# Rows that enter the projections unnormed, with their RMS factors applied when the banks are evacuated

### What does this kernel compute?

```python
def rms_norm(x, g):
    y = x * lax.rsqrt(jnp.mean(x * x, axis=-1, keepdims=True) + RMS_EPS)
    return y * g
...
h = rms_norm(x, norm_mix_g)                       # block 1
split_cols(h @ w_in)                              # q, k, v, forget, nsa, gates
...
for l in range(2):                                # block 2
    h = rms_norm_2(x, g_pre[l])
    q_h, f_h, i_h, z_h, q_a, k_a, v_a, z_a = split(h @ w_in_2[l])
    ...
    y = concat([o_h, o_a]) @ w_out_2[l]
    x = x + rms_norm_2(y, g_post[l])
```

### Which lines change?

The turned rows are no longer multiplied by their factor 1/rms. At the start the raw x is turned; in the layers x·g is. A token bank is multiplied by the factor of its partition in the evacuation. For feature banks the factors are laid along the tokens: two 128x128 diagonals of -2/rms (DVE), a product with a matrix of -0.5 (PE), and a copy to rs_rows (DVE). These banks are evacuated by VectorE, with that multiplication; before, ScalarE copied them. The squares and sums come later in each engine's order. Also, weight loads after the experts (load NARROW + 4 on) are sent as two halves, each with its own semaphore.

```diff
             def norm_turns(a):
+                pe.wait_ge((ld_x, ld_x1)[a], 16)
                 for k in range(KT):
-                    pe.wait_ge(norm_x, 2 * a + k // 4 + 1)
-                    m = turn128(norm_at(a, k), scr[:, a * D + k * P:a * D + (k + 1) * P])
+                    m = turn128(norm_at(a, k), x_tok[:, a * D + k * P:a * D + (k + 1) * P])
...
+            def factor_rows(n):
+                pe.wait_ge(norm_ms, TT + n + 1)
+                T.matmul(ps[:, 7, 0:S], minus_half[:, 0:1].to_broadcast([P, P]), rs_rows, start=True,
+                         stop=True).then_inc(rows_mm, 1)
...
+            def factor_diagonal(n):
+                dve.wait_ge(norm_rs, TT)
+                if n:
+                    dve.wait_ge(pre_rs, 2 * n)
+                c = 4 if n else 2
+                for a in range(TT):
+                    m = ts(rs_rows[:, a * P:(a + 1) * P], ident, stat[:, c + a:c + a + 1], -2.0, ALU.mult, ALU.mult)
+                m.then_inc(norm_ms, 1)
+
+            def factor_out(n):
+                dve.wait_ge(rows_mm, n + 1)
+                dv(V.tensor_copy(rs_rows, ps[:, 7, 0:S]))
...
-            def pre_scale(l, a):
+            def pre_rows(l, a):
                 dve.wait_ge(ld_pre, 16 * (l + 1))
-                dve.wait_ge(pre_rs, 2 * l + a + 1)
                 for h in range(2):
...
-                    V.scalar_tensor_tensor(scr[:, c], x_tok[:, c], stat[:, 4 + a:5 + a], g_row[:, h * 512:(h + 1) * 512],
-                                           ALU.mult, ALU.mult).then_inc(pre_x, 1)
+                    dve.wait_ge(x_new, 4 * (l + 1) + b + 1)
+                    tt(scr[:, c], x_tok[:, c], g_row[:, h * 512:(h + 1) * 512], ALU.mult).then_inc(pre_x, 1)
...  (VectorE, the gates; likewise za, f and q in the layers)
+                b, f = feature_at(T_GATE, t)
+                if f:
+                    c = (4 * ((t - T_GATE) // 4) + 2 * b) * S
+                    settle()
+                    dve.wait_ge(taken, t + 1)
+                    tt(gates[:, c:c + 512].rearrange("p (f t) -> p f t", f=2), ps[:, b, :].rearrange("p (f t) -> p f t", f=2),
+                       rs_rows.unsqueeze(1).to_broadcast([P, 2, S]), ALU.mult).then_inc(out_free[b], 1)
...  (VectorE, between the layers)
-                feed(2 * t1 + 2)
-                pre_sum(l + 1, 0)
+                pre_rows(l + 1, 0)
                 feed(2 * t1 + 3)
-                pre_scale(l + 1, 0)
-                feed(2 * t1 + 6)
                 pre_los(l + 1, 0, 0)
                 pre_los(l + 1, 0, 1)
+                feed(2 * t1 + 6)
                 y_part(l, 1, 0)
                 y_sum(l, 1)
                 y_part(l, 1, 1)
                 y_add(l, 1)
-                feed(2 * t1 + 7)
-                pre_sum(l + 1, 1)
+                pre_rows(l + 1, 1)
                 feed(2 * t1 + 8)
-                pre_scale(l + 1, 1)
-                feed(2 * t1 + 9)
                 for c in range(2):
                     pre_los(l + 1, 1, c)
+                pre_sum(l + 1, 0)
+                pre_sum(l + 1, 1)
+                feed(2 * t1 + 9)
...  (ScalarE, the start)
+            norm_his(0, 0)
+            feed(2)
+            norm_his(0, 1)
+            feed(6)
             norm_square(0)
-            feed(2)
-            norm_his(0, 0)
-            feed(4)
-            norm_his(0, 1)
             feed(8)
-            norm_square(1)
             norm_his(1, 0)
             norm_his(1, 1)
+            norm_square(1)
...  (ScalarE, between the layers)
                 feed(2 * t1 + 3)
-                pre_squares(l + 1, 0)
+                pre_his(l + 1, 0)
                 feed(2 * t1 + 6)
-                pre_his(l + 1, 0)
                 y_squares(l, 1)
                 feed(2 * t1 + 8)
+                pre_his(l + 1, 1)
+                pre_squares(l + 1, 0)
                 pre_squares(l + 1, 1)
                 feed(2 * t1 + 9)
-                pre_his(l + 1, 1)
```

More of the change, by code:

```diff
@@ L50 @@
 WIDE, NARROW = N_FIRST + RING, N_FIRST + 6 * N_EXP
+PARTED = NARROW + RING
 PRM = {}
@@ L181, in beside_block1 @@
 def beside_block1():
-    table = {3: [("lower", 0)], 5: [("fox_sums", 0)], 7: [("fox_norms", 0)], 9: [("fox_sums", 1), ("fox_q", 0)],
+    table = {3: [("lower", 0)], 4: [("factor_diagonal", 0), ("factor_rows", 0)], 5: [("fox_sums", 0)], 6: [("factor_out", 0)], 7: [("fox_norms", 0)], 9: [("fox_sums", 1), ("fox_q", 0)],
              11: [("forget", 0), ("fox_norms", 1)], 12: [("log_in", 0), ("nsa_gates", 0)], 13: [("fox_k", 0)],
@@ L201, in beside_layer @@
     b, j0 = T_L2 + L2_TAKES * l, L1_JOBS + SWA_PAIRS * l
-    table = {b + take: [(name, (l, i))] for take, name, i in (
-        (4, "rope", 0), (7, "swa_sides", 0), (8, "rope", 1), (9, "rope", 2), (10, "swa_sides", 1), (11, "swa_sides", 2))}
+    table = {b + take: [(name, l + 1 if name == "factor_out" else (l, i))] for take, name, i in (
+        (5, "factor_out", 0), (7, "swa_sides", 0), (8, "rope", 1), (9, "rope", 2), (10, "swa_sides", 1), (11, "swa_sides", 2))}
+    table[b + 4] = [("factor_diagonal", l + 1), ("factor_rows", l + 1), ("rope", (l, 0))]
     at_takes(table, [(j0 + i, tuple(b + take for take in takes)) for i, takes in enumerate(ATT_2)])
@@ L305, in build @@
         pick = sb("pick", 8, F32R)[:, :]
-        comb_r = sb("comb_r", 64, F32R)[:, :]
+        at_r = col()
+        rs_rows = sb("rs_rows", S)[:, :]
+        comb_r = sb("comb_r", 64, F32R, at_r)[:, :]
         assert col() <= 53200
@@ L377, in build @@
         dve_step, act_step, pool_step = sem("dve_step"), sem("act_step"), sem("pool_step")
-        norm_sq, norm_ms, norm_rs, norm_x, norm_T, norm_hi, norm_lo = (
+        norm_sq, norm_ms, norm_rs, rows_mm, norm_T, norm_hi, norm_lo = (
             sem("norm_" + n) for n in ("sq", "ms", "rs", "x", "T", "hi", "lo"))
@@ L430, in build @@
             ahead_of[load], last[s] = last.get(s), load
+        tails, tail_of = {}, {}
+        for s in (4, 5):
+            tails[s] = max(in_slot[load] for load in in_slot if slot_of(load) == s)
+        for load in range(PARTED, len(halves)):
+            s = 4 + load % 2
+            tails[s] += 1
+            tail_of[load] = (s, tails[s])
         def hi_of(p):
@@ L452, in landed @@
                 return ld_first, 16
+            if load in tail_of and part >= 2:
+                return slot_ld[tail_of[load][0]], 16 * tail_of[load][1]
             return slot_ld[slot_of(load)], 16 * in_slot[load]
@@ L582, in sp_program @@
                 before, s = ahead_of[load], slot_of(load)
+                if load in tail_of:
+                    for h in range(2):
+                        for p in pieces:
+                            if p.load == before and p.part // 2 == h:
+                                sp.wait_ge(w_lo_done[p.lo], p.lo_count)
+                        c = slice(h * HALF // 2, (h + 1) * HALF // 2)
+                        if h == 0:
+                            sem_ = slot_ld[s]
+                        else:
+                            sem_ = slot_ld[tail_of[load][0]]
+                            sp.wait_ge(sem_, 16 * (tail_of[load][1] - 1))
+                        nc.sync.dma_start(ring[:, s * HALF + c.start:s * HALF + c.stop], panels[index, :, c]).then_inc(sem_, 16)
+                    continue
                 if before is None:
@@ L1160, in hg_turn @@
                     pair_turns(ZI + 2 * b * P, b, zb3).then_inc(back_T, 1)
-            table = {"fox_q": fox_q, "fox_k": fox_k_, "nsa_side": nsa_side, "scores": scores, "turn": turn,
+            table = {"factor_rows": factor_rows, "fox_q": fox_q, "fox_k": fox_k_, "nsa_side": nsa_side, "scores": scores, "turn": turn,
                      "values": values, "compress": compress, "swa_sides": swa_sides, "level": level, "cross": cross,
@@ L1754, in combine @@
                 row_sum(1)
[L1755 to L1759, removed]
+                pre_rows(0, 0)
+                row_sum(2)
+                pre_los(0, 0, 0)
+                row_sum(3)
+                pre_los(0, 0, 1)
+                pre_rows(0, 1)
                 feed(2 * T_L2 + AHEAD)
-                pre_sum(0, 1)
-                pre_scale(0, 1)
                 for c in range(2):
                     pre_los(0, 1, c)
+                pre_sum(0, 0)
+                pre_sum(0, 1)
             def rope(arg):
@@ L1935, in pre_sum @@
                    ALU.add).then_inc(pre_ms, 1)
-            def pre_scale(l, a):
+            def pre_rows(l, a):
                 dve.wait_ge(ld_pre, 16 * (l + 1))
-                dve.wait_ge(pre_rs, 2 * l + a + 1)
                 for h in range(2):
-                    c = slice((2 * a + h) * 512, (2 * a + h + 1) * 512)
-                    V.scalar_tensor_tensor(scr[:, c], x_tok[:, c], stat[:, 4 + a:5 + a], g_row[:, h * 512:(h + 1) * 512],
-                                           ALU.mult, ALU.mult).then_inc(pre_x, 1)
+                    b = 2 * a + h
+                    c = slice(b * 512, (b + 1) * 512)
```

(50 more changed lines are left out.)

### What did one profiled run look like?

One profiled execution on the slowest core, in us unless ns is written; L12 is line 12 of the kernel. 1 busy time (PEld: TensorE's weight loads), 2 busy tenths in 40 slices (PEclk: granted clock), 3 DMA queues, 4 the chain that ended last, 5 costly groups with the idle time before them and its releaser, 6 DMA issues.

```text
span 981.5 us, 18320 instructions
## 1 busy us (share of the span) xinstructions
PE 960.9 (98%) x7041; PEld 819.8 (84%) x7041; DVE 817.3 (83%) x1608; ACT 673.2 (69%) x1358; POOL 51.4 (5%) x48
## 2 busy tenths in 40 slices
PE   7999999999999999999999999999999999999997
PEld 6878989977888888888878999887887999988786
DVE  5999868868999999999988878798578977697684
ACT  6476676557889889898875577856456477765652
POOL 1202000001001020020000000000001000000010
PEclk9999999999999999999999999999999999999999
DMA  8643272444999999999954543344453444333421
GB/s 348 224 172 120 104 291 103 166 171 187 387 372 355 408 371 343 401 361 377 388 209 152 194 148 130 128 144 162 151 214 136 179 145 164 130 128 133 172 86 43
DMA packets 32232, 210.98 MB, mean 215 GB/s; under 512 B 3600, under 2 KB 3600, under 8 KB 9360
## 3 DMA queue, kind: packets, MB, share of 16 engines
q1 hardware_dynamic: 30560, 204.22, 55.1%
q10 hardware_dynamic: 1584, 5.56, 1.6%
HBM read 208.72 MB, written 1.05 MB: 214 GB/s over the span
## 4 chain that ended last, share of the span: by engine, by line
PE 84%; DVE 8%; ACT 5%; issue 2%; POOL 1%; DMA 0%; DVEq 0%; POOLq 0%; ACTq 0%
PE ps L614 24%; PE ps L616 23%; PE ps L615 23%; PE ps L619 4%; DVE w_lo L463 2%; PE ps L781 2%; PE ps L811 2%; PE ps L1120 1%; ACT w_hi L2089 1%; ACT s_buf L2133 1%; ACT buf_c L2089 1%; POOL stat L475 1%; DVE s_buf L1403 1%; DMA head<-in_head 0%; DVE scr L463 0%
## 5 line engine op out<-in xcount | busy, mean ns | idle before, releaser
L463 DVE TENSOR_TENSOR w_lo<-ring,w_hi 128x512 fp32r<-128x512 f32 (+1 forms) x624 | 393.0, 681 | 63.7 <-ACT w_hi L2089 62.4
L2089 ACT ACTIVATE w_hi<-ring 128x512 fp32r<-128x512 f32 (+1 forms) x624 | 355.3, 623 | 92.8 <-PE ps L616 88.4
L614 PE MATMUL ps<-w_hi,op_rows 128*128 128x512 f32 (+2 forms) x784 | 306.7, 391 | 9.8 <-ACT zin L2505 2.8
L616 PE MATMUL ps<-w_hi,op_rows 128*128 128x512 f32 (+2 forms) x784 | 301.0, 384 | 0.0
L615 PE MATMUL ps<-w_lo,op_rows 128*128 128x512 f32 (+2 forms) x784 | 300.6, 383 | 0.0
L614 PEld LDWEIGHTS ps<-w_hi,op_rows 128*128 128x128 f32 x784 | 147.3, 188 | 42.4 <-DVE w_lo L463 7.7
L616 PEld LDWEIGHTS ps<-w_hi,op_rows 128*128 128x128 f32 x784 | 147.3, 188 | 29.6
L615 PEld LDWEIGHTS ps<-w_lo,op_rows 128*128 128x128 f32 x784 | 147.5, 188 | 27.6 <-issue 0.5
L614 PE MATMUL ps<-op_rows,w_hi 128*128 128x256 f32 x544 | 158.4, 291 | 0.0
L615 PE MATMUL ps<-op_rows,w_hi 128*128 128x256 f32 x544 | 153.7, 283 | 0.0
L616 PE MATMUL ps<-op_rows,w_lo 128*128 128x256 f32 x544 | 153.7, 283 | 0.0
(11 more groups left out here) (277 smaller groups left out, 1138.5 us busy)
## 6 DMA issues: line engine op xcount, KB each, us to landing
ring<-in_panels SPq DMA_DIRECT2D x161, 1024.0 KB, 5.0
keys<-in_panels SPq DMA_DIRECT2D x16, 1024.0 KB, 7.1
two_ends<-in_panels SPq DMA_DIRECT2D x16, 1024.0 KB, 7.3
cst<-in_c ACTq DMA_DIRECT2D x1, 1229.0 KB, 8.8
ring<-in_panels ACTq DMA_DIRECT2D x2, 512.0 KB, 5.9
buf_a<-in_pre ACTq DMA_DIRECT2D x2, 512.0 KB, 5.9
keys<-in_post ACTq DMA_DIRECT2D x2, 512.0 KB, 3.4
head<-in_head ACTq DMA_DIRECT2D x1, 580.0 KB, 4.4
```

The costliest lines, as they stand in the source:

```text
L463: return V.tensor_tensor(o, a, b, op)
L614: T.matmul(o, l[0], r[0], start=start, stop=False)
L616: return T.matmul(o, l[1], r[0], start=False, stop=stop)
L2089: return A.activation(o, a, ACT.Copy, scale=scale)
```

### How fast was the old version?

| what | before |
|---|---|
| median of 3 runs | 983.77 us (983.37 to 989.74) |
| profiled execution, its time and its span | 983.33 us, 981.5 us |
| PE busy | 960.9 us (98%) |
| PEld busy | 819.8 us (84%) |
| VectorE (DVE) busy | 817.3 us (83%) |
| ScalarE (ACT) busy | 673.2 us (69%) |
| GpSimd (POOL) busy | 51.4 us (5%) |
| chain of waits | PE 84%, DVE 8%, ACT 5%, issue 2%, POOL 1% |
| PE waiting for ACT zin (L2505) | 2.8 us, 2 times |
| PE waiting for DVE op_rows (L463, L1268) | 2.0 us and 2.0 us, 2 times each |
| PE waiting for DVE w_lo (L463) | 1.6 us, 3 times |

### What was expected?

TensorE was taken to bound the kernel, busy 98% of the span, with only about 20 us idle to win. 983.8 + 3.2 + 1 + 1 + 1 - 1 = 989.0 us; predicted 988.5 us, 8 times in 10 between 983 and 994.

### Faster or slower?

Slower: a run takes 3.0% more time than it did.

The changed kernel takes 1015.0 us (median of 6 runs, 1012.38 to 1016.39) against 983.6 us (6 runs) before: a ratio of 1.0303, 95% interval 1.0285 to 1.032. It is slower by 3%.

What follows compares the result with a forecast made beforehand.

Steps and rivals of the forecast that it cites:

- no change beyond 1%: Whole kernel: time within 1% of before, chance 0.85; faster by over 1% 0.02, slower by over 1% 0.13.
- Three small products and diagonals: plus 1 us.: Laying row factors along the tokens: the three small products and the diagonals were to add 1 us.
- VectorE's 32 evacuations: Feature banks: about 0.68 us each, 22 us, VectorE from 76% to near 90%; mostly hidden, plus 1 us.
- Between the layers: plus 3.2 us, from the order.: Before layer 1: weight pieces and remainders move behind row work; the take starts near 752.7 instead of 749.48, plus 3.2 us.
- The start: plus 1 us.: Kernel start: transposes perhaps 0.8 us sooner, but ScalarE rounds two pieces and squares behind its row copies; plus 1 us.
- Before layer 0: nothing.: Where rows enter before layer 0: removing the wait for row factors was to change nothing.
- A relieved ScalarE gives back 1 us.: ScalarE, relieved of work, was to give back 1 us, a minus in the sum.
- The rival: Posed with the experiments, without a stated chance: VectorE is overloaded by 32 evacuations, the main cause of the loss.

### Why was the prediction wrong?

The prediction was 988.5 us, no change beyond 1%; the kernel takes 1015.0 us. The main cause of the slowdown: TensorE, which executes in order, stands 3.8, 3.3 and 3.9 us in front of the three small products that lay the row factors along the tokens, until VectorE has formed the diagonals, and runs near half clock (0.50 and 0.55) after two of these waits. With the products alone moved three or four takes later the kernel took 1000.6 us, a ratio of 1.0158 instead of 1.0303: 14.3 of some 30 us came back. With the old order of weights between the layers put back as well the ratio was 1.0108, 4.9 us less, and with the last 8 feature banks copied by ScalarE again, their factors left out, 1.0026, 8.1 us less.

Point by point:

- *"Three small products and diagonals: plus 1 us."* This is the step that failed: the wait for the diagonals stood at nothing. The term priced what the operations take (a product of two matmuls took about 0.6 us where it did not wait, the pair of diagonals 0.4 us) and not when the diagonals are ready. Both stand behind take 4, but in layer 0 VectorE arrives there about 3 us after TensorE, as the trace before already shows: the operation that VectorE did there began at 532.75 us, while TensorE left take 4 near 530 us (538.04 us in the changed kernel, less the 8.09 us by which that kernel is late there). The measured wait is 11.0 us, eleven times the term, before any loss of clock.
- *VectorE's 32 evacuations: weights are ready four takes ahead, so most is hidden, plus 1 us.* Right for 24 of them, wrong for 8. In 61 us of the feature banks of layer 0, before its last ones, TensorE has no gap with VectorE busy 83% (the forecast said near 90%). But the q banks come where VectorE has an unbroken chain for f, and a bank that is not free stops TensorE however far the weights are ahead: 2.2 us in each layer, and half clock after it. With the products moved later and the old order between the layers, giving only these 8 banks back to ScalarE (without their factors) took the ratio from 1.0108 to 1.0026, 8.1 us; 4.4 us of it are the two waits, and the mean clock of the two traces is 0.991 and 0.996.
- *Between the layers: plus 3.2 us, from the order.* The mechanism was right and the wait nearly so: TensorE waited 3.27 us for the remainders instead of 0.71. Half clock after it (0.53 for 3.6 us) was not in the sum. Putting the order back alone made this stage 4.4 us shorter in the trace; with the products moved later, it made the kernel 4.9 us faster.
- *The start: plus 1 us.* It was 2.0 us (first product at 11.64 us, not 9.66). The transposes did not come 0.8 us sooner: the products that warm TensorE up ended at 8.2 us, after 6.96 us instead of 5.67. That is not the change: in two other runs with the same start they took 5.7 us, the transposes began at 6.80 us and the first product at 10.39 us, 0.7 us later than before, with the clock at 0.54 from 11.0 to 14.5 us behind it.
- *Before layer 0: nothing.* The entry of the rows itself cost nothing: the stage of its first takes took 18.57 us with the products moved, 18.59 before.
- *A relieved ScalarE gives back 1 us.* It gave nothing. TensorE's wait for ScalarE's tile zin was 3.5 us against 2.8, although ScalarE was busy 14.5 us less.
- *Clock.* The sum had no term for it. The granted clock averaged 0.988 against 1.000, and TensorE's busy time rose by 13.7 us with six matmuls more. Each of the six falls that cost it time follows a wait of 1.9 us or more. 512-column matmuls start every 0.43 us in the stretch at half clock (34.52, 34.95, 35.38) and every 0.226 us at full clock (27.41 to 28.99 in seven steps). The Trainium skill, "TensorE: Matmul & The Clock Gate", section "Back-to-back issue gap", gives the spacing of isolated matmuls as the columns over 1.2 GHz, or over 2.4 GHz and 2.5 ns more, which is 427 and 216 ns here; the trace agrees at the low level and is 10 ns above it at the high one.

The rival, that VectorE was simply overloaded, falls: with all 32 banks taken from it (their factors left out) the ratio was still 1.0246, and TensorE still waited 10.4 us for the diagonals. With the products moved and the order put back as well, it was 1.0043. Of what is left, that trace has 2.9 us at the start (93.32 us to the first product of attention values instead of 90.40); the start's order and the small product of block 1 were not separated.

### What carries over to other kernels?

In a kernel of in-order engines, a take number is a place in each engine's program and not a time. Before TensorE is given an operation that needs another engine's result, read from the trace when that engine reaches the place, and put the consumer some takes behind it; the result here was not needed before take 11 in the layers and take 25 in block 1. Price every new wait of an otherwise full TensorE with the clock that may be lost after it, and look at each evacuation by what stands ahead of it in its engine's queue, not by the engine's busy share.

### What was not expected of the hardware?

Waits of about 2.2 us in a TensorE that was otherwise full were followed by a fall of the granted clock (0.55 from 651.70 to 655.50 us, 0.54 from 897.50 to 904.90 us), while one of 3.31 us, at 538 us, was not (1.00 until 545 us). In the run with the order between the layers put back it was the other way at that place: the clock was 0.53 from 542 to 544 us, as its window shows:

```profile
542.00:544.00 2.00, 2.00 (x6) 1.57 (x6) 1.94 (x3) 0.00 (x0) 0.00 (x0) 0.53 0.00 0
```

A wait of 1.8 us for zin in the kernel before was not followed by a fall either (1.00 from 909 to 917 us), while one of 1.92 us in the changed kernel was (0.62 from 941.49 to 946.00 us). And not every fall stands behind a long wait: with the products moved later the clock was 0.52 from 225.5 to 229 us, though TensorE had waited at most 0.5 us in the 10 us before.

So the same wait costs differently from one trace to the next, and one trace of a kernel with such waits is uncertain by some microseconds: the six runs of the changed kernel lie between 1012.38 and 1016.39 us. What decides whether the clock falls was not settled here.
